# Gate-up weights of every group loaded in halves, and the shared expert's down weights loaded into another tile

## The diff under test

The gate-up weights of every group from the second turn on are loaded in two halves (`gate_halves`): the first is issued when the group that used the slots before is through the first half of its contraction (`half_ps`, now counted up in every `gate_up`), the second when it is done. PE waits for the second half (`gu_rest_in`) only at `j == J // 2`. Slot 0 of the first turn goes in halves too. The shared down weights are loaded into `x`, before the first turn's loads; so the routing tables move from `x` into `w_router`, `work` and `small`.

```diff
@@ -233,7 +233,7 @@
         xg = part(work, 0, 2, J, P)
         sh_hidT = part(work, 5632, FT * SEQ)
         sh_act, sh_hidden = part(work, 4992, FF), part(work, 5248, FF)
-        sh_down = xT.rearrange("p j t -> p (j t)")
+        sh_down = x.rearrange("p a d -> p (a d)")
         silu, hid, hidT = part(work, 2048, 2, FF), part(work, 2560, 2, FF), part(work, 3072, 2, FT, P)
         R0 = 3584
         score, choice, kept, replaced = (part(work, R0 + 128 * i, TT, NE) for i in range(4))
@@ -241,13 +241,13 @@
         chosen = chosen2[:, :, 0, :]
         gate, slot = (part(work, R0 + 128 * i, TT, NE) for i in (6, 7))
         best8 = part(work, R0 + 1024, TT * NG, 8)
-        scratch = x.rearrange("p a d -> p (a d)")
-        table, tableT = part(scratch, 0, TT, 2, NE), part(scratch, 256, TT, P)
-        perm = part(scratch, 512, 2 * NE)
-        key, above = part(scratch, 640, NE), part(scratch, 704, NE)
-        load_col, key_col, rank_col = (scratch[:, 768 + i:769 + i] for i in range(3))
-        flags, flags_sum = part(scratch, 1024, BLOCKS, NE), part(scratch, 1280, EXTRA)
-        listed, listed_id = part(scratch, 1536, BLOCKS, NE), part(scratch, 1792, BLOCKS, NE)
+        scratch = w_router.rearrange("p j e -> p (j e)")
+        table, perm = part(scratch, 0, TT, 2, NE), part(scratch, 256, 2 * NE)
+        key, above = part(scratch, 384, NE), part(scratch, 448, NE)
+        tableT = part(work, R0 + 1152, TT, P)
+        load_col, key_col, rank_col = (small[:, 144 + i:145 + i] for i in range(3))
+        flags, flags_sum = part(work, R0, BLOCKS, NE), part(work, R0 + 256, EXTRA)
+        listed, listed_id = part(work, R0 + 512, BLOCKS, NE), part(work, R0 + 1152, BLOCKS, NE)
 
         (g_sum, g_rank, g_pen) = (small[:, 16 * i:16 * i + 16] for i in range(3))
         top8 = part(small, 48, TT, 8)
@@ -286,7 +286,7 @@
         gu_in = [sem(f"gu_in{s}") for s in range(5)]
         ln2_in = sem("ln2_in")
         first_in = sem("first_in")
-        tail_gu_in, tail_dn_in = ([sem(f"tail_{n}_in{s}") for s in range(5)] for n in ("gu", "dn"))
+        gu_rest_in, tail_dn_in = [sem(f"gu_rest_in{s}") for s in range(5)], [sem(f"tail_dn_in{s}") for s in range(5)]
         dn_in = [sem(f"dn_in{s}") for s in range(5)]
         out_stored = sem("out_stored")
         x_ready, x_split = sem("x_ready"), sem("x_split")
@@ -396,7 +396,8 @@
 
                 def piece(s, i, n):
                     cols = slice(i * GU // n, (i + 1) * GU // n)
-                    sp.dma_start(gate_up_of(s)[:, cols], expert_gu(layer, e[s])[:, cols]).then_inc(gu_in[s], 16)
+                    sp.dma_start(gate_up_of(s)[:, cols], expert_gu(layer, e[s])[:, cols])\
+                      .then_inc(gu_in[s] if i < n // 2 else gu_rest_in[s], 16)
 
                 for i in range(4):
                     if i < 3:
@@ -407,14 +408,14 @@
                         piece(s, i, 4)
                 for i in range(2):
                     if i < 1:
-                        sp.wait_ge(half_ps, layer + 1)
+                        sp.wait_ge(half_ps, layer * (GROUPS - 1) + 1)
                     else:
                         sp.wait_ge(gu_ps, g)
                     for s in (3, 4):
                         piece(s, i, 2)
                 sp.wait_ge(sh_ps, TT * (layer + 1))
-                piece(0, 0, 1)
-                sp.dma_start(sh_down, shared_w_down[layer].rearrange("(p j) n -> p (j n)", j=FT)).then_inc(sdn_in, 16)
+                for i in range(2):
+                    piece(0, i, 2)
                 sp.wait_ge(dn_ps, 2 * g - 2)
                 for s in (1, 2):
                     sp.dma_start(down_of(s), expert_dn(layer, e[s])).then_inc(dn_in[s], 16)
@@ -422,37 +423,37 @@
                 for s in (3, 4):
                     sp.dma_start(down_of(s), expert_dn(layer, e[s])).then_inc(dn_in[s], 16)
 
+            def gate_halves(layer, g, before, slots, e):
+
+                for i, landed in enumerate((gu_in, gu_rest_in)):
+                    cols = slice(i * GU // 2, (i + 1) * GU // 2)
+                    if i == 0:
+                        sp.wait_ge(half_ps, before)
+                    else:
+                        sp.wait_ge(gu_ps, g - 1)
+                    for s in slots:
+                        sp.dma_start(gate_up_of(s)[:, cols], expert_gu(layer, e[s])[:, cols]).then_inc(landed[s], 16)
+
             def load_group(layer, it, u):
 
                 g = it * 2 + (layer * GROUPS + 2 + u)
                 slots = (0, 1, 2) if u == 0 else (3, 4)
                 e = {s: expert_at(it * TURN + (FIXED + s)) for s in slots}
-                sp.wait_ge(gu_ps, g - 1)
-                for s in slots:
-                    sp.dma_start(gate_up_of(s), expert_gu(layer, e[s])).then_inc(gu_in[s], 16)
+                gate_halves(layer, g, it * 2 + (layer * (GROUPS - 1) + u), slots, e)
                 sp.wait_ge(dn_ps, g * 2 - 2)
                 for s in slots:
                     sp.dma_start(down_of(s), expert_dn(layer, e[s])).then_inc(dn_in[s], 16)
 
-            def load_gate_halves(layer, g, slots):
-
-                e = {s: expert_at(NE - TURN + s) for s in slots}
-                sp.wait_ge(gu_ps, g - 1)
-                for part_, landed in enumerate((gu_in, tail_gu_in)):
-                    cols = slice(part_ * GU // 2, (part_ + 1) * GU // 2)
-                    for s in slots:
-                        sp.dma_start(gate_up_of(s)[:, cols], expert_gu(layer, e[s])[:, cols]).then_inc(landed[s], 16)
-                return e
-
             def load_last_turn(layer):
 
                 g = layer * GROUPS + GROUPS - 2
-                e = load_gate_halves(layer, g, (0, 1, 2))
+                e = {s: expert_at(NE - TURN + s) for s in range(TURN)}
+                gate_halves(layer, g, layer * (GROUPS - 1) + GROUPS - 4, (0, 1, 2), e)
                 sp.wait_ge(dn_ps, 2 * g - 2)
                 for s in (0, 1, 2):
                     sp.dma_start(down_of(s), expert_dn(layer, e[s])).then_inc(dn_in[s], 16)
                 g += 1
-                e = load_gate_halves(layer, g, (3, 4))
+                gate_halves(layer, g, layer * (GROUPS - 1) + GROUPS - 3, (3, 4), e)
                 sp.wait_ge(dn_ps, 2 * g - 2)
                 for half, landed in enumerate((dn_in, tail_dn_in)):
                     cols = slice(half * BANK, (half + 1) * BANK)
@@ -509,6 +510,9 @@
                 k += 1
                 sp.wait_ge(x_ready, 4 * layer + 2)
                 load_fixed(layer, 1, (), (1,))
+                sp.wait_ge(xT_ps, 2 * (2 * layer + 2))
+                sp.wait_ge(x_split, TT * (layer + 1))
+                sp.dma_start(sh_down, shared_w_down[layer].rearrange("(p j) n -> p (j n)", j=FT)).then_inc(sdn_in, 16)
                 load_first_turn(layer)
                 with sp.Fori(1, TURNS - 1) as it:
                     for u in range(2):
@@ -768,21 +772,21 @@
                                   start=(tt == 0), stop=(tt == TT - 1))
                 t.then_inc(xg_ps, 1)
 
-            def gate_up(g, u, slots, turns, halves=False, last=False, bank=5):
+            def gate_up(g, u, slots, turns, rest=None, bank=5):
                 pe.wait_ge(xg_ev, 3 * g + (4, 1)[u])
                 for s in slots:
                     pe.wait_ge(gu_in[s], turns[s])
                 tiles = [(s, a, a + LIGHT) for s, a in zip((slots[0],) + slots, range(0, P, LIGHT))] if len(slots) == 3 else \
                         [(s, a, a + SLOTS) for s, a in zip(slots, range(0, P, SLOTS))]
                 for j in range(J):
-                    if last and j == J // 2:
+                    if rest and j == J // 2:
                         for s in slots:
-                            pe.wait_ge(tail_gu_in[s], 16 * (g // GROUPS + 1))
+                            pe.wait_ge(gu_rest_in[s], rest[s])
                     for s, a, b in tiles:
                         t = pe.matmul(ps[a:b, bank, :], xg[:, u, j, a:b],
                                       gate_up_of(s)[:, j * BANK:(j + 1) * BANK],
                                       start=(j == 0), stop=(j == J - 1))
-                    if halves and j == J // 2 - 1:
+                    if j == J // 2 - 1:
                         t.then_inc(half_ps, 1)
                 t.then_inc(gu_ps, 1)
 
@@ -935,8 +939,13 @@
 
                 def gates_of(it):
 
-                    return [it * 16 + 16 * (TURNS * layer + 1)] + [it * 16 + 16 * ((TURNS + 4) * layer + 5)] * 2 \
-                        + [it * 16 + 16 * ((TURNS + 2) * layer + 3)] * 2
+                    return [it * 16 + 16 * (TURNS * layer + 1)] + [it * 16 + 16 * ((TURNS + 2) * layer + 3)] * 2 \
+                        + [it * 16 + 16 * ((TURNS + 1) * layer + 2)] * 2
+
+                def rests_of(it):
+
+                    return [it * 16 + 16 * (TURNS * layer + 1)] + [it * 16 + 16 * ((TURNS + 1) * layer + 2)] * 2 \
+                        + [it * 16 + 16 * (TURNS * layer + 1)] * 2
 
                 def downs_of(it):
 
@@ -945,7 +954,7 @@
```

(12 more changed lines are left out.)

## What the kernel has to compute

```python
def swiglu(x, w_gate_up, w_down):
    gate, up = jnp.split(x @ w_gate_up, 2, axis=-1)
    return (jax.nn.silu(gate) * up) @ w_down
...
def moe(x, w_router, bias, w_gate_up, w_down, ws_gate_up, ws_down):
    B, S, D = x.shape
    xf = x.reshape(B * S, D)
    idx, w = route(xf, w_router, bias)
    y = routed_experts(xf, idx, w, w_gate_up, w_down) + swiglu(xf, ws_gate_up, ws_down)
    return y.reshape(B, S, D)
```

## Where the time went without the edit

| | |
|---|---|
| median of 3 runs (lowest, highest) | 1310.89 us (1310.57, 1313.78) |
| the profiled execution | 1311.98 us, span 1309.6 us |
| PE, ACT, DVE busy | 94%, 26%, 22% of the span |
| moved | 455.07 MB, mean 347 GB/s |
| chain that ended last | PE 66%, DMA 26% |
| PE waits for gate-up weights | 30.9 us (slots 3, 4) and 8.5 us (slots 1, 2) |
| expert stretches | about 180 to 630 us and 840 to 1290 us |

### Its profile

One profiled execution on the slowest core, in us unless ns is written; L12 is line 12 of the kernel. 1 busy time (PEld: TensorE's weight loads), 2 busy tenths in 40 slices (PEclk: granted clock), 3 DMA queues, 4 the chain that ended last, 5 costly groups with the idle time before them and its releaser, 6 DMA issues.

```text
span 1309.6 us, 19342 instructions
## 1 busy us (share of the span) xinstructions
PE 1226.4 (94%) x7421; PEld 621.6 (47%) x7422; DVE 290.2 (22%) x671; ACT 342.5 (26%) x881; POOL 0.2 (0%) x4
## 2 busy tenths in 40 slices
PE   9998999999999888999999989999999998888996
PEld 5454554444444443444478555544444444344442
DVE  1233541101111111111305923511111111111013
ACT  1233323222222222222114532232222222222221
POOL 0000000000000000000000000000000000000000
PEclk9999999999999998999999999999999999999899
DMA  8363679999999999999853337699999999999995
GB/s 291 129 272 113 239 266 375 425 423 426 425 423 426 428 425 425 424 426 419 331 213 130 129 119 280 248 369 426 428 423 423 425 427 424 425 425 424 426 419 205
DMA packets 64767, 455.07 MB, mean 347 GB/s; under 512 B 5824, under 2 KB 6224, under 8 KB 30672
## 3 DMA queue, kind: packets, MB, share of 16 engines
q1 hardware_dynamic: 64720, 454.41, 84.8%
HBM read 453.34 MB, written 1.05 MB: 347 GB/s over the span
## 4 chain that ended last, share of the span: by engine, by line
PE 66%; DMA 26%; DVE 2%; ACT 2%; issue 1%; SPq 1%; DVEq 0%
PE ps L782 21%; DMA odd<-in_moe_w_gate_up 19%; PE ps L575 9%; PE ps L821 8%; PE ps L753 5%; PE ps L602 4%; PE ps L586 4%; DMA w_dn<-in_moe_w_down 4%; PE ps L832 4%; DMA w_gu<-in_moe_w_gate_up 2%; PE ps L843 2%; PE ps L932 1%; DMA stream<-in_hgrn_w_in 1%; PE ps L797 1%; PE ps L921 1%
## 5 line engine op out<-in xcount | busy, mean ns | idle before, releaser
L1193 ACT ACTIVATE work<-ps 128x256 f32<-128x256 f32 (+3 forms) x252 | 119.8, 477 | 609.2 <-PE ps L782 422.8
L782 PE MATMUL ps<-odd,work 128*64 128x512 f32 x832 | 198.4, 632 | 31.3 <-DMA odd<-in_moe_w_gate_up 30.9
L782 PE MATMUL ps<-stream,work 128*32 128x512 f32 x768 | 171.1, 598 | 12.6 <-DMA w_gu<-in_moe_w_gate_up 8.5
L782 PE MATMUL ps<-w_gu,work 128*32 128x512 f32 x768 | 171.1, 598 | 0.0
L575 PE MATMUL ps<-stream,xT 128*128 128x512 f32 x320 | 142.8, 597 | 0.3 <-ACT xT L1193 0.2
L1858 DVE TENSOR_TENSOR y_lo<-ps,y_hi 128x512 fp32r<-128x512 f32 x104 | 72.0, 692 | 302.2 <-ACT y_hi L1193 302.2
L782 PEld LDWEIGHTS ps<-odd,work 128*64 128x64 f32 x832 | 67.3, 145 | 149.5 <-issue 149.5
L1853 DVE SCALAR_TENSOR_TENSOR work<-work,small,ps 128x256 f32<-128x256 f32 x52 | 25.0, 480 | 477.3 <-ACT work L1193 462.8
L753 PE MATMUL ps<-pick,x_hi 128*128 128x256 f32 x416 | 114.3, 307 | 0.0
L753 PEld LDWEIGHTS ps<-pick,x_hi 128*128 128x128 f32 x416 | 78.9, 190 | 58.9 <-issue 58.9
L753 PE MATMUL ps<-pick,x_lo 128*128 128x256 f32 x416 | 103.5, 282 | 0.0
(11 more groups left out here) (224 smaller groups left out, 1063.3 us busy)
## 6 DMA issues: line engine op xcount, KB each, us to landing
w_gu<-in_moe_w_gate_up SPq DMA_DIRECT2D x44, 2048.0 KB, 22.9
odd<-in_moe_w_gate_up SPq DMA_DIRECT2D x44, 2048.0 KB, 24.4
w_dn<-in_moe_w_down SPq DMA_DIRECT2D x52, 1024.0 KB, 25.5
odd<-in_moe_w_down SPq DMA_DIRECT2D x48, 1024.0 KB, 22.2
stream<-in_moe_w_gate_up SPq DMA_DIRECT2D x22, 2048.0 KB, 16.6
stream<-in_moe_w_down SPq DMA_DIRECT2D x24, 1024.0 KB, 23.9
odd<-in_moe_w_gate_up SPq DMA_DIRECT2D x16, 1024.0 KB, 17.1
stream<-in_hgrn_w_in SPq DMA_DIRECT2D x8, 2048.0 KB, 8.1
```

The costliest lines, as they stand in the source:

```text
L782: t = pe.matmul(ps[a:b, bank, :], xg[:, u, j, a:b], gate_up_of(s)[:, j * BANK:(j + 1) * BANK], start=(j == 0), stop=(j == J - 1))
L1193: return nc.scalar.activation(out_, in_, func, **kw)
```

## Forecast, written ahead of the run

The prediction took the full DMA load queue to bound both expert stretches. From 1310.9 us it took off 8 us for gap and moved weights and added 6 us for shorter rows, about 1309 us, range 1303 to 1316 us.

## Measured

Change in run time: +0.19%.

| | before | after |
|---|---|---|
| median of 18 runs (lowest, highest) | 1312.34 us (1310.57, 1317.52) | 1315.34 us (1313.76, 1318.16) |
| ratio to before, 95% interval | | 1.0019 [1.0011, 1.0027] |
| the profiled execution, its span | 1311.98 us, 1309.6 us | 1316.17 us, 1313.7 us |

What follows compares the result with a forecast made beforehand.

Steps and rivals of the forecast that it cites:

- two other cases: 1303 us if the slower rate belongs to the stretch's end, not to halves; 1316 us if it holds over both whole stretches.
- no change: Whole kernel: about 1309 us from 1310.9 us, called likeliest, with more weight on faster than on slower.
- The queue decides: Both expert stretches: engines full at 425 GB/s for 350 us, so earlier halves and removed PE waits gain nothing extra.
- The lower rate, put at 6 us: Gate-up loads: rows of 8 KB, not 16 KB, move 419 and 420 GB/s against 425; 9 us over 700 us, 6 taken.
- The gap and the moved shared weights, put at 8 us: Second turn's first group: idle gaps partly filled, 2.5 us of shared down weights moved out; about 4 us gained per layer.
- 1.2 to 1.5 us of gap stay per layer: Around the second turn's first group: the idle time left, where engines had idled 3.0 and 2.7 us.
- strongest way to the other side: Lower rate over the whole of both stretches, 9 us, and only 2 us per layer from the gap: 1316 us; no chance given.

## Afterwards

### Why the prediction was wrong in its direction: the lower rate was under-priced and the gap over-priced

The prediction gave 1309 us from 1310.9 us, with 1303 and 1316 us for its two other cases, and called no change likeliest, with more weight on faster than on slower. The kernel took 1315.34 us against 1312.34 us, a ratio of 1.0019 [1.0011, 1.0027]: within 0.3% of the time before, but clearly on the slower side.

**The main cause of the outcome.** Rows of gate-up weights of 8 KB in place of 16 KB cost 8 to 9 us in a queue of loads that is always full, as each row has a price beside its bytes; the smaller gap and the moved shared weights give back only about 6 us. Two kernels with the same loads, bytes and waits, of which one splits each gate-up load by partition (rows of 16 KB) and one by column (rows of 8 KB), took 1314.82 and 1323.49 us, at 425 and 420 GB/s with the engines equally full. With rows of 4 KB it was 1342.24 us and 412 GB/s.

**The queue decides, so early halves gain nothing while it is full.** This was right. In both expert stretches the share of the DMA engines stayed at 1.01, and PE's waits for weights did not fall: 47.5 us after, 40.9 us before. They only moved from the gate-up weights to the down weights behind them. Where the queue has its gap the early issue does gain: with the same short rows issued late the kernel took 1.0074 of the time before and not 1.0019, 7.2 us more. The page "Perfetto Trace Analysis" of the Trainium skill, section "DMA Optimizations", says that splitting loads may help where the DMA engines are generally idle. The runs agree: with halves only in the second of a layer's 12 turns (a turn is five experts), where the engines had idle time, and the shared weights moved, the kernel was 5.0 us faster than before, while halves in the nine full turns behind it took 7.5 us (about 5.4 to 9.6).

**The lower rate, put at 6 us: the first step that failed.** The prediction saw the right rows: 419 and 420 GB/s where halves were loaded already, 425 elsewhere. It worked out 9 us from them over the 700 us of both stretches, and then took 6 us, by applying the drop to the 210 MB of newly halved weights alone (6.4 us by the same arithmetic). But 420 GB/s was the rate of a mixture of halved gate-up and whole down weights, so the drop belongs to the whole time of the stretches, not to the halved part of the bytes. Measured as such it is 350 x (425 / 420 - 1) = 4.2 us in each 350 us, 8.3 us in two, and 8.1 (ratios) or 8.7 us (medians) between the two kernels that differ in their rows alone. The times alone would leave 5.6 to 10.7 us; it is the rates that put it above 8: 420 GB/s in all four 350 us stretches with gate-up rows of 8 KB, 424 or 425 in the eight with rows of 16 KB (four kernels).

**The gap and the moved shared weights, put at 8 us: the second step that failed, by about as much.** The mechanism was right and the size too large. With halves in the second turn alone, and the shared weights moved, the kernel was 5.0 us faster (3.1 to 6.8), with the shorter rows of 12 loads still paid for, an estimate of 1 us as 100 loads cost 8.1 to 8.7. So the term is worth about 6 us (4.1 to 7.8). The prediction let 1.2 to 1.5 us of gap stay per layer; 1.9 and 2.0 us stayed in the trace of the change. With the shared weights moved alone the kernel ran at 1.0005 [0.9992, 1.0018] of the time before, since the gap grew from 3.0 to 5.0 us and from 2.5 to 4.9 us: the moved megabyte by itself gained nothing. That it is worth something together with loads that are issued sooner is argued from the gap and not shown, as early halves without the move were not run.

**The sum.** -6 us (gap and move) + 8.1 to 8.7 us (rows) = +2.1 to +2.7 us, and +2.5 us was measured (0.19% of 1312.34 us). The prediction had -8 + 6. Each of the two terms was off by about 2 us, both to the same side, so that neither made up for the other. The prediction's strongest way to the other side, the lower rate over the whole of both stretches (9 us) and less from the gap (4 us), named the cause rightly, and came to +5 us.

**Rivals that fell.** The number of loads: as many loads with whole rows ran at 425 GB/s and 1.0012 of the time before. The early issue: without it the rate was 420 GB/s as well, and the kernel slower still, 1.0074. SyncE held up at issue, 20% of the chain that ended last after the change: with the same short rows issued late it has 2% of the chain, and the rate is 420 GB/s all the same; nor do the engines run short of packets (share 1.01; 1.02 with rows of 4 KB, where SyncE has 26% of the chain). The clock: 420 GB/s in both stretches, with 0.98 and 1.00 granted.

**What stays open.** The rows of 8 KB within one load also lie apart in HBM, as another load fetches what is between them. Rows of 16 KB that lie apart (the split by partition) ran at the full 425 GB/s, so that spacing alone has no price there, but gate-up rows of 8 KB end to end were not tested. The price is not quite the same for each row (10 to 11 ns of an engine in the first step, 12 to 13 in the second). How the 6 us divide between the smaller gap and the move is not shown.

In the two profiled executions the part between the two expert stretches was 2.3 us longer after the change than before (from the last scatter of the first to the first expert load of the second, 202.3 and 200.0 us). The traces show where. PE's wait there for the recurrence's weights and the window behind it, before and then after:

```profile
PE ps L586 <- DMA stream<-in_hgrn_w_in: 1.1, 1, 1.1
```

```profile
665.00:670.00 5.00, 5.00 (x25) 4.41 (x24) 0.00 (x0) 0.00 (x0) 0.00 (x0) 1.00 0.92 349
```

```profile
PE ps L590 <- DMA stream<-in_hgrn_w_in: 2.0, 1, 2.0
```

```profile
665.00:670.00 5.00, 4.87 (x15) 3.97 (x16) 0.00 (x0) 0.04 (x1) 0.00 (x0) 0.66 1.01 383
```

PE waited 0.9 us longer, and behind the wait TensorE's clock was granted at 0.66 of full speed over 5 us (in windows of 1 us it is at 0.50, the lower level of 1.2 GHz, for some 3.4 us), which is 5 x 0.34 = 1.7 us of its work. The five other kernels that were run needed 199.3 to 200.3 us for that part, with waits of 1.1 to 1.8 us, and have no such fall of the clock there. Whether it comes with the change or with that one execution is not shown; a part of the 2.5 us may be it.

### What to carry to other kernels

Before a load is split, ask how full the queue is at that place: where the engines idle, an earlier half fills part of the gap, and where they are full it buys nothing and its shorter rows cost. Halve there alone: with the shared weights moved in both, that made this kernel 0.38% faster, and halving everywhere 0.19% slower. A rate read in a stretch with the same mixture of loads is applied to the time of the whole stretch. And a load that is moved out of a full stretch gains nothing by itself if the next loads are issued no sooner: here the queue's gap grew by 4.4 us, for 5.0 us moved out.

### What the hardware showed that I had not expected

A row has a price that still counts at 8 and 16 KB. Cutting the gate-up rows from 16 to 8 KB made 12,800 packets more and cost 8.1 to 8.7 us on 16 engines. Worked out from these, an estimate is 10 to 11 ns of one engine for each packet. From 8 to 4 KB it is 25,600 packets and 18.8 to 20.2 us, an estimate of 12 to 13 ns each. The page "DMA: Bandwidth & Descriptors" of the Trainium skill, section "Specifications", puts the least transfer for line rate at 512 B. Here the rate fell far above that: with the gate-up rows at 8 KB it was 420 and at 4 KB 412 GB/s, against 425 at 16 KB, and the measurement decides.
